# A two-layer gMLP/Fourier and window-attention trunk on eight cores: scratch stores issued by ScalarE, norms and loads moved, the Fourier stage reordered

## The edit

- The stores of `xbo` and `sgo` are issued by ScalarE, right after it has written each buffer, and no longer by SyncE.
- In the first group of stage 1 the norms of the next group stand behind the `v` and `gb` steps, two ahead of each of the first two `ga`, and the turns behind the last two `u`. SyncE's first x load of that set waits until block 4 of w_in has landed.
- The loads of the context are a step of the list (`cxl`) and no longer ahead of it; the context's norms are of their own, ahead of the other steps; the stretches over which part1, part2 and part3 (weight loads of layer 1 among them) are spread begin and end earlier.
- The first block of w_in is loaded after piece 5 of the ada weights (was 3), the other four after piece 7 (was 6).
- Stage 2: `S1` of the next group stands ahead of `S2` and `M2` of the same piece, and the copy of `S1` piece 0 (was piece 3) is VectorE's.
- Stage 3: the first half of the first two tiles' input has a buffer of its own, `ya0`, loaded ahead of stage 2, and the `op` steps of tiles 0 and 1 stand ahead of all rounds.

```diff
--- before.py
+++ after.py
@@ -306,6 +306,7 @@
     b = Map(nc, xd_at, 4096)
     krd = [b.t("krd%d" % i, [128, 256], BF16) for i in range(2)]
     ropeT = [b.t("ropeT%d" % i, [128, 128]) for i in range(3)]
+    ya0 = Map(nc, hTl_at + 2048, 2048).t("ya0", [128, 4, 256], BF16)
     b = rk.again()
     ogT = [b.t("ogT%d" % i, [128, 8, 128], BF16) for i in range(2)]
     qr = [b.t("qr%d" % i, [128, D], BF16) for i in range(2)]
@@ -323,16 +324,18 @@
     def steps_1():
 
 
-        ctx = [("cnorm", 0), ("cnorm", 1), ("cturn", 0), ("cturn", 1), ("cxb", 0), ("cxb", 1), ("cv", 0), ("cv", 1)]
+        ctx = [("cturn", 0), ("cturn", 1), ("cxb", 0), ("cxb", 1), ("cv", 0), ("cv", 1)]
         ctx += [("cgb", g) for g in range(4)]
         for h in range(4):
             ctx += [("cga", h), ("cu", h), ("cmix", h), ("cz", h)]
         ctx += [("cf", g) for g in range(4)]
-        gates = [("adal", (0, cb)) for cb in (8, 9, 10, 11)]
+        gates = [("adal", (0, cb)) for cb in (8, 9, 10, 11)] + [("cxl", 0), ("cxl", 1)]
         part1 = [("ada", (0, cb)) for cb in (8, 9, 10, 11)]
         part1 += [("gx", (0, 0)), ("gx", (0, 1)), ("gc", (0, 0)), ("gc", (0, 1)), ("wol", 0), ("wol", 1)]
+        part1 += [("cnorm", 0), ("cnorm", 1)]
         for k in range(8):
-            part1 += ctx[4 * k:4 * k + 2] + [("wo", k)] + ctx[4 * k + 2:4 * k + 4] + ([("wol", k + 2)] if k < 6 else [])
+            part1 += ctx[4 * k:4 * k + 4] + [("wo", k)] + ([("wol", k + 2)] if k < 6 else [])
+        part1 += ctx[32:]
         for j in range(2):
             part1 += [("co", (j, 0)), ("co", (j, 1)), ("cfin", j)]
         part1 += [("adal", (1, ADA1[0])), ("adal", (1, ADA1[1]))]
@@ -348,15 +351,17 @@
         main = []
         for m in range(8):
             for j in range(4):
-                main += [("xb", 4 * m + j)] + ([("norm", 4 * m + 4 + j)] if m < 7 else [])
+                main += [("xb", 4 * m + j)] + ([("norm", 4 * m + 4 + j)] if 0 < m < 7 else [])
             for j in range(4):
                 main += [("v", 4 * m + j), ("gb", (m, j))]
             for h in range(4):
-                main += [("ga", (m, h)), ("u", (m, h))] + ([("turn", (m + 1, h))] if m < 7 else [])
+                main += [("norm", 4 + j) for j in (2 * h, 2 * h + 1)] if m == 0 and h < 2 else []
+                main += [("ga", (m, h)), ("u", (m, h))] + ([("turn", (m + 1, h))] if 0 < m < 7 else [])
+                main += [("turn", (1, j)) for j in (2 * h - 4, 2 * h - 3)] if m == 0 and h >= 2 else []
                 main += [("mix", (m, h - 1))] if h else []
             main.append(("mix", (m, 3)))
         out, at = [("norm", t) for t in range(4)] + [("turn", (0, h)) for h in range(4)], 0
-        for part, lo, hi in ((gates, 24, 25), (part1, 40, 140), (part2, 142, 206), (part3, 206, 210), (part4, 232, 246)):
+        for part, lo, hi in ((gates, 25, 31), (part1, 40, 132), (part2, 134, 196), (part3, 196, 200), (part4, 232, 246)):
             out += main[at:lo]
             for i in range(lo, hi):
                 out.append(main[i])
@@ -369,8 +374,8 @@
         out = [("S1", (0, i)) for i in range(4)]
         for g in range(5):
             for i in range(4):
+                out += [("S1", (g + 1, i))] if g < 3 else []
                 out += ([("S2", (g - 1, i))] if g > 0 else []) + ([("M2", (g, i))] if g < 4 else [])
-                out += [("S1", (g + 1, i))] if g < 3 else []
         return out
 
     PE_ROUND = (("s13", 4), ("s14", 4), ("op1", 1), ("kTt", 2), ("lo0", 5), ("g0", 2), ("s00", 3), ("s01", 3), ("lo1", 5),
@@ -387,7 +392,9 @@
     def rounds(table):
 
         last = max(lag for _, lag in table)
-        return [(w, r - lag) for r in range(NT + last) for w, lag in table if 0 <= r - lag < NT]
+        out = [(w, r - lag) for r in range(NT + last) for w, lag in table if 0 <= r - lag < NT]
+        early = [s_ for s_ in out if s_[0][:2] == "op" and s_[1] < 2]
+        return sorted(early, key=lambda s_: (s_[1], s_[0])) + [s_ for s_ in out if s_ not in early]
 
     S1, S2 = steps_1(), steps_2()
 
@@ -698,7 +705,8 @@
                     e.wait_ge(*C.at("yh", 3))
                 z = take_z(("op", k, cb))
                 for kk in range(8):
-                    y_ = yh[:, kk - 4, k * 128:(k + 1) * 128] if k < 2 and kk >= 4 else yTg[k // 2 % 2][:, kk, k % 2 * 128:(k % 2 + 1) * 128]
+                    y_ = (yh[:, kk - 4, k * 128:(k + 1) * 128] if k < 2 and kk >= 4 else
+                          ya0[:, kk, k * 128:(k + 1) * 128] if k < 2 else yTg[k // 2 % 2][:, kk, k % 2 * 128:(k % 2 + 1) * 128])
                     i = e.matmul(out=P.f[z][:], lhsT=y_,
                                  rhs=wout[:, kk, cb * 512:(cb + 1) * 512], start=kk == 0, stop=kk == 7)
                 i.then_inc(P.full[z], 1)
@@ -796,11 +804,15 @@
                     e.wait_ge(*C.at("stx", k - 3))
                 e.wait_ge(*P.filled((w, k)))
                 e.copy(out=xbo[k % 3][:], in_=P.f[z][:]).then_inc(P.free[z], 1)
+                e.wait_ge(*P.emptied((w, k)))
+                e.dma_start(out=d_xb.ap()[k * 128:(k + 1) * 128, :], in_=xbo[k % 3][:]).then_inc(*C.landed("stx", k, k % 3))
             elif w == "gb":
                 i = 4 * k[0] + k[1]
                 if i >= 3:
                     e.wait_ge(*C.at("sts", i - 3))
                 silu((w,) + k, sgo[i % 3], 512)
+                e.wait_ge(*P.emptied((w,) + k))
+                e.dma_start(out=d_sgb.ap()[:, k[1], k[0] * 512:(k[0] + 1) * 512], in_=sgo[i % 3][:]).then_inc(*C.landed("sts", i, i % 3))
             elif w in ("ga", "cga"):
                 i = sga_of[w, k]
                 if i >= 2:
@@ -846,7 +858,7 @@
 
 
         for w, (g, i) in S2:
-            if w == "S1" and i < 3:
+            if w == "S1" and i > 0:
                 z, n = P.of((w, g, i))
                 e.wait_ge(*P.filled((w, g, i)))
                 e.copy(out=ap(GT[g], 8 * i, [[32, 2], [64, 64], [1, 8]]), in_=ap(P.f[z], 0, [[512, 2], [1, 64], [64, 8]])
@@ -980,8 +992,10 @@
         n_v = 0
         for w, k in S1:
             if w == "norm":
-                if k > 4 and k % 4 > 0:
+                if 4 < k < 8 or k > 8 and k % 4 > 0:
                     norm(k - 1)
+                if k == 7:
+                    norm(7)
             elif w == "turn":
                 m, kp = k
                 if m >= 2:
@@ -989,7 +1003,7 @@
                 turned((w,) + k, 0, 0, hT[m % 2], (2 * kp, 2 * kp + 1), 512)
             elif w == "v":
                 m, j = k // 4, k % 4
-                if j == 0 and m < 7:
+                if j == 0 and 0 < m < 7:
                     norm(4 * m + 7)
                 if k >= 2:
                     e.wait_ge(*P.emptied(("v", k - 2)))
@@ -1086,7 +1100,7 @@
 
 
         for w, (g, i) in S2:
-            if w == "S1" and i == 3:
+            if w == "S1" and i == 0:
                 z, n = P.of((w, g, i))
                 e.wait_ge(*P.filled((w, g, i)))
                 e.tensor_copy(out=ap(GT[g], 8 * i, [[32, 2], [64, 64], [1, 8]]), in_=ap(P.f[z], 0, [[512, 2], [1, 64], [64, 8]])
@@ -1235,13 +1249,13 @@
             o = e.memset(adab[i][:], 0.0)
         o.then_inc(*C.done("zero", 0))
         e.wait_ge(*C.at("zero", 0))
-        e.wait_ge(*C.at("aw", (0, 3)))
+        e.wait_ge(*C.at("aw", (0, 5)))
         e.dma_start(out=ap(win, 3 * 4096, [[1, 4096]]), in_=d_win0.ap()[:, 3 * 4096:4 * 4096]).then_inc(*C.landed("wl", 3, 3))
         for w, k in S1:
             if w == "norm":
                 rstd("rstd", k, ss[k % 4], "sq")
                 if k == 3:
-                    e.wait_ge(*C.at("aw", (0, 6)))
+                    e.wait_ge(*C.at("aw", (0, 7)))
                     for blk in WIN0[1:]:
                         e.dma_start(out=ap(win, blk * 4096, [[1, 4096]]), in_=d_win0.ap()[:, blk * 4096:(blk + 1) * 4096]
                                     ).then_inc(*C.landed("wl", blk, blk))
@@ -1379,8 +1393,6 @@
         for cb in range(4, 8):
             e.wait_ge(*P.filled(("ada", 0, cb - 4)))
             ada_load(0, cb)
-        for j in range(2):
-            e.dma_start(out=cxt[j][:], in_=d_ctx.ap()[j * 128:(j + 1) * 128, :]).then_inc(*C.landed("cxl", j, j))
         for w, k in S1:
             if (w, k) == ("gb", (7, 3)):
                 for j in range(29, 32):
@@ -1392,19 +1404,16 @@
                         e.dma_start(out=ap(XR[jc], 0, [[1, 4096]], 64 * r2, 64),
                                     in_=bass.AP(d_xb, (32 * r2 + 8 * jc) * 512, [[64 * 512, 64], [1, 4096]])).then_inc(*C.landed("xrl", jc, jc))
             if w == "norm" and k < NT - 4:
+                if k == 0:
+                    e.wait_ge(*C.at("wl", 4))
                 e.wait_ge(*C.at("xn", k))
                 x_load(k + 4)
-            elif w == "xb":
-                e.wait_ge(*P.emptied((w, k)))
-                e.dma_start(out=d_xb.ap()[k * 128:(k + 1) * 128, :], in_=xbo[k % 3][:]).then_inc(*C.landed("stx", k, k % 3))
-            elif w == "gb":
-                i = 4 * k[0] + k[1]
```

(9 more changed lines are left out.)

## The computation

```python
# D=1024, S=4096, ctx 256 tokens; per sample, f32 inputs
for layer in range(2):
    shift, scale, gate = split(silu(c) @ ada_w[layer] + ada_b[layer], 3)      # the same from c_ctx for the context
    h = rms_norm(x, norm_g[layer]) * (1 + scale) + shift
    if layer == 0:                                       # mixer_ab, for x and for ctx
        u, v, g_a, x_b, g_b = split(h @ w_in)            # 5 x 512 columns
        y_a = u * (spatial_w @ layer_norm(v) + spatial_b) * silu(g_a)         # in chunks of 128 tokens, 4 heads
        y_b = real(fft2(x_b, axes=(tokens, 128 channels))) * silu(g_b)        # 4 groups of 128 channels
        y = concat(y_a, y_b) @ w_out
        ctx = ctx + gate_c * y_ctx
    else:                                                # 16 heads of 64, 4 KV heads, window +-128, sink, 2-D rotary
        q, k, v, g = split(h @ w_in)
        o = window_attention(q, k, v, k_ctx, v_ctx, sink)
        y = (o * silu(g)) @ w_out_c
    x = x + gate * y
return rms_norm(x, final_g)
```

## Baseline

| what | value |
|---|---|
| median of 3 runs | 1309.25 us (1307.1 to 1311.41) |
| the profiled execution's own time | 1303.41 us |
| its span | 1301.6 us (the slowest of 8 cores, 1286.8 to 1301.6) |
| PE / DVE / ACT / POOL busy | 1172.0 (90%) / 772.4 (59%) / 621.5 (48%) / 415.1 us (32%) |
| chain that ended last | PE 78%, DMA 8%, DVE 4%, issue 4%, SPq 3%, POOL 2%, ACT 2% |
| HBM | 112.62 MB read, 33.55 MB written |

### Profiler output for the unedited kernel

How to read it: one execution, slowest core, us unless ns; L and a number is a source line. 1 busy time by engine, 2 the same in 40 slices (tenths; PEclk the granted TensorE clock), 3 DMA queues, 4 the chain that set the end, 5 groups by cost and what they waited for, 6 DMA issues and landing times.

```text
span 1301.6 us, 29617 instructions; the slowest of 8 cores (1286.8 to 1301.6 us)
## 1 busy us (share of the span) xinstructions
PE 1172.0 (90%) x9560; PEld 592.2 (45%) x9560; DVE 772.4 (59%) x1444; ACT 621.5 (48%) x828; POOL 415.1 (32%) x513
## 2 busy tenths in 40 slices
PE   2569889999999797589999999999999999999985
PEld 0334345544445356234544445454444544454442
DVE  0124355654345336456777777777777777777763
ACT  1022231322321136035766667676666667676672
POOL 1112143532354210023333423333343433334321
PEclk9989889999999999799999999999999999999997
DMA  9994332416784876500221212121121212112001
GB/s 245 261 224 133 127 110 90 138 41 227 221 279 104 173 178 207 179 21 3 68 70 37 86 52 85 38 76 62 50 72 53 86 36 87 52 52 70 18 34 49
DMA packets 61507, 136.52 MB, mean 105 GB/s; under 512 B 6064, under 2 KB 40240, under 8 KB 55472
## 3 DMA queue, kind: packets, MB, share of 16 engines
q1 hardware_dynamic: 59344, 123.06, 29.9%
q0 software_dynamic: 2016, 11.57, 5.2%
HBM read 112.62 MB, written 33.55 MB: 112 GB/s over the span
## 4 chain that ended last, share of the span: by engine, by line
PE 78%; DMA 8%; DVE 4%; issue 4%; SPq 3%; POOL 2%; ACT 2%; DVEq 0%; POOLq 0%; ACTq 0%
PE p L715 21%; PE p L488 11%; PE p L773 9%; PE p L702 9%; PE p L739 6%; PE p L759 6%; PE p L480 5%; PE p L688 4%; DMA xb_scratch<-s_xbo 4%; DMA s_awst<-ada_w 2%; PE p L501 1%; PE p L455 1%; DMA yT_scratch<-s_ya 1%; DMA s_yTg<-yT_scratch 1%; PE p L464 1%
## 5 line engine op out<-in xcount | busy, mean ns | idle before, releaser
L903 ACT ACTIVATE s_PT<-p 128x1024 bf16<-128x1024 f32 x316 | 310.4, 1026 | 86.4 <-PE p L739 84.8
L715 PE MATMUL p<-s_winc,s_hTl 128*128 128x512 bf16 x1280 | 299.9, 382 | 1.8 <-DVE s_hTl L1141 1.8
L488 PE MATMUL p<-s_hT,s_win 128*128 128x512 bf16 x768 | 181.9, 387 | 12.4 <-ACT s_xbo L798 11.2
L715 PEld LDWEIGHTS p<-s_winc,s_hTl 128*128 128x128 bf16 x1280 | 120.4, 98 | 146.0 <-issue 19.7
L480 PE MATMUL p<-s_win,s_hT 128*128 128x512 bf16 x512 | 125.0, 396 | 17.1 <-DVE s_hT L949 8.6
L1343 POOL TENSOR_TENSOR s_og<-s_on,s_sgl 128x512 bf16<-128x512 f32 x64 | 105.6, 1651 | 61.9 <-DVE s_on L1203 58.6
L773 PE MATMUL p<-s_wo,s_ogT 128*128 128x512 bf16 x512 | 123.9, 387 | 1.4 <-ACT s_ogT L909 1.4
L702 PE MATMUL p<-s_wout,s_yTg 128*128 128x512 bf16 x496 | 118.4, 381 | 6.5 <-DMA s_yTg<-yT_scratch 6.5
L488 PEld LDWEIGHTS p<-s_hT,s_win 128*128 128x128 bf16 x768 | 74.7, 99 | 103.9 <-issue 25.5
L1182 DVE TENSOR_TENSOR s_PT<-s_PT,s_maskb 128x1024 bf16<-128x1024 bf16 x124 | 115.8, 934 | 0.9 <-ACT s_PT L903 0.7
L1332 POOL TENSOR_TENSOR s_qr<-s_ra,s_rb 128x512 bf16<-128x512 f32 x64 | 81.2, 1268 | 74.2 <-DVE s_rb L1161 74.2
(11 more groups left out here) (164 smaller groups left out, 1754.1 us busy)
## 6 DMA issues: line engine op xcount, KB each, us to landing
s_xt<-x SPq DMA_DIRECT2D x32, 512.0 KB, 9.9
s_x1t<-x SPq DMA_DIRECT2D x32, 512.0 KB, 3.5
out<-s_x1t SPq DMA_DIRECT2D x32, 512.0 KB, 2.7
s_awst<-ada_w SPq DMA_DIRECT2D x12, 1024.0 KB, 13.0
s_awstl<-ada_w SPq DMA_DIRECT2D x12, 1024.0 KB, 6.9
s_yTg<-yT_scratch SPq DMA_DIRECT2D x15, 512.0 KB, 4.7
s_win<-w_in_ab POOLq DMA_DIRECT2D x5, 1024.0 KB, 19.9
s_winc<-w_in_c POOLq DMA_DIRECT2D x5, 1024.0 KB, 23.7
```

Source lines behind the costliest of these rows:

```text
L488: i = e.matmul(out=P.f[z][:, 0:nt], lhsT=win[:, blk, k, c * 128:(c + 1) * 128], rhs=h[:, k, :], start=k == 0, stop=k == 7)
L715: i = e.matmul(out=P.f[z][:], lhsT=hT1[k % 2][:, kk, :], rhs=winc[:, blk, kk, :], start=kk == 0, stop=kk == 7)
L903: e.activation(out=PT[i % NP][:], in_=ap(P.f[z], 0, [[1, 1024]]), func=AF.Exp, scale=0.125).then_inc(P.free[z], 1)
```

## Forecast, written ahead of the run

TensorE was taken to bound the kernel from about 100 us on, idling behind transfers at a lower clock where the change acts. Terms 4 + 9 + 8 + 1 - 2 = 20 us less gave 1289 us, range 1277 to 1303.

## Measured

New time over old: 0.9875, so faster.

The time after is 0.9875 of the time before, measured on one chip, 95% interval 0.985 to 0.9899. On 1308.17 us, the median before on that chip, this is 16.4 us less, about 1291.8 us. (The ratio leaves out two disturbed executions after, of 1311.10 and 1474.05 us, that a plain median of its four runs, 1302.41 us, would hold.) In the profiled execution after (1293.73 us, slowest core 1292.0 us) the spans are 1277.0 to 1292.0 us, with a median over the cores of 1284.9 us where it was 1296.7. So the two profiled executions are 9.6 us apart in their slowest cores and 11.8 us in their median cores, less than the 16.4 us of the ratio.

The account below looks back on a forecast made before the run.

Parts of the forecast that it names:

- The mechanism named for the stores: Stage 1, first group: the first xbo store's 17.55 us in the chain read as SyncE held by the norm steps' x loads.
- term for the first group: Stores on ScalarE, norms behind v and gb: about 7 us of waits on xbo and vh go, plus 2 us of clock.
- 2 us set against it for ScalarE's issues: ScalarE's stream: 64 more issues, on an engine busy only 4.36 us of 20, add 2 us.
- The moved lists: Weight loads of layer 1 move with their part of the list; nothing was counted for them.
- Start: Kernel start: a later block of w_in frees bandwidth for ada weights; 4 us of TensorE's longest wait, 20.9 us, go.
- Handover: Into stage 3: early ya0 removes the 6.5 us wait for yTg; early products overlapping the second tile's norm give 1.5 more.
- Fourier order: Stage 2, the Fourier stage: the new order saves 1 us, an estimate without a profile row.
- The strongest rival of the prediction: Delayed w_in and x loads become new waits, ScalarE's stores starve TensorE in all eight groups: 1313 us; chance of slower 0.06.

## Review

### Why the prediction came out as it did

The prediction was 1289 us, 20 us less, and the measured ratio gives 1291.8 us, 16.4 us less. The direction and the sum were near, but the sum is one of errors that cancel, and part of its nearness is luck.

**Main cause.** The stores of xbo and sgo left SyncE. Moved alone in the kernel before, without the rest of the change, they gave 8.2 us (ratio 0.9937, interval 0.9914 to 0.9959). With them put back alone in the changed kernel, it took 0.9965 of the time before, not 0.9875: 11.8 of the 16.4 us. The two sizes come from two places.

The first place is the first groups of the changed kernel. Here a store lands behind what its issuer has queued before it: with the stores on SyncE behind four x loads of 512 KB, the first one took 22.60 us to land; with those four loads issued by ScalarE instead, at the same time, it took 12.13 us, and TensorE's wait of 10.4 to 14.3 us near 89 us went. In the kernel before that wait was 1.8 to 9.3 us. So with the x loads that the change put right ahead of the first stores, the stores' move also keeps the change from making this wait longer, and the 11.8 us are not all time that the kernel before had lost.

The Trainium skill, "DMA: Bandwidth & Descriptors", section "Queues, rings and completion order", says that SyncE and ScalarE each own a row of rings on the same 16 DMA engines, that a ring is consumed in order, and that an engine goes round robin between rows by packets. The traces agree: 22.60 us behind the loads in one queue, 12.13 us beside them. The same page of the Trainium skill, section "Issuing engines are not separate DMA queues", says that issuing from several engines will "only save the time on the sequencer it takes to initiate the DMA"; here it changed the landing by 10.5 us, and the measurement decides.

The second place is the last group of stage 1, where the stores moved alone have nearly all their yield. Its first xbo buffer is needed again by the fourth copy. A store is issued only when its issuer comes to it: in the slowest core before, the buffer was full at 432.73 us and SyncE, at four `ya` stores, issued the store at 437.86 us, and the buffer was in use again 13.1 us later. Over the eight cores of each run (us):

| kernel | full to issue | issue to next use | TensorE's wait on xbo | first xbo copy of the group to the first Fourier product |
|---|---|---|---|---|
| before | 3.2 to 5.4 | 11.6 to 13.1 | 2.4 to 5.9 | 43.0 to 47.0 |
| before, with the stores moved | 0.1 | 10.8 to 12.7 | 0 to 0.4 | 38.8 to 39.3 |
| changed, weight lists back | 0.1 | 12.6 to 13.1 | 0.3 to 0.8 | 39.2 to 39.7 |
| changed, stores back | 3.3 to 9.6 | 1.9 to 2.0 | 0 | 38.8 |
| changed | 0.1 | 4.5 to 7.4 | 0 | 38.8 |

By these rows TensorE waits for what the two times together have above 12.4 us (18.26 us and a wait of 5.86, 14.77 us and a wait of 2.36). The stores' move takes away the first time, the moved weight lists shorten the second, and either of them alone takes the wait away. This is 7.4 us of the median core, 46.2 to 38.8, and undoing one part of the change does not show it.

**The mechanism named for the stores was wrong at the place it was read.** The prediction took the 17.55 us of the first xbo store in the chain of waits for SyncE being held by the norm steps' x loads. The timeline of before has that buffer written by 71.34 us and the store issued at 71.40:

```profile
70.75 0.59 ACT L798 CAST s_xbo<-p 128x512 bf16<-128x512 f32 x1 [36.34 <-PE p L480]
```

```profile
71.40 0.33 SPq L1399 DMA_DIRECT2D xb_scratch<-s_xbo  x1
```

A piece named DMA in the chain runs from the issue to the landing; whoever issued it had already been there. The held issuer was real at the end of stage 1 (5.1 us), behind `ya` stores and not x loads. The prediction also put all these waits into its term for the first group, and most of them lie elsewhere: the longer wait on xbo, 5.9 us, is at 451.7 us, as it noted, and the wait on vh of 4.8 us is at 141.9 us, in the second group. The first group itself, from its first xbo copy to the next group's, became only 1.9 us shorter (medians of the cores, 50.3 and 48.4 us). The term, 9 us with 2 us set against it for ScalarE's issues, was 7 us net; undone it measured 11.8, alone 8.2. The 2 us against it did not show: an issue occupies ScalarE's queue for 0.33 us.

**The moved lists were counted as nothing, and by the ratio they cost some 8 us.** With only the stretches of the weight lists put back the ratio was 0.9814 (0.9741 to 0.9887), about 8.0 us faster than the change, whose interval (0.985 to 0.9899) overlaps. The wait that they cost is on every core. In the slowest core before, the load of the first ada piece of layer 1 was used 9.9 us after its issue, with four products of w_in in between; in the change the xb products ahead of it were done at 284.9 us, SyncE issued the piece at 286.28, right behind an x load that had waited for its norm, and TensorE waits 8.1 to 11.3 us on every core, in the slowest one 10.37:

```profile
285.86 0.33 SPq L1372 DMA_DIRECT2D s_xt<-x  x1
286.28 0.39 SPq L1364 DMA_DIRECT2D s_awstl<-ada_w  x1
```

```profile
295.28 1.93 PE L462 MATMUL p<-s_awstl,s_scd 128*32 128x256 f32 x16 [10.37 <-DMA s_awstl<-ada_w]
```

This is why the 6 to 7 us won by group 2 have vanished at group 8 (+1.6 us). The same move also has a yield, as the Fourier stage takes 42.7 us with it and 50.2 without (medians of the cores): with the lists back, 10.0 us are won at group 8 and only 0.8 are left at the last Fourier product. The kernel without the move still ends 6.9 us earlier in the median core, and where it wins that behind the Fourier stage is not shown. The prediction set no term against the move, and this is its largest error.

**Start, 4 us forecast.** The ada weights did come earlier when the block of w_in no longer shared the DMA engines: 6.2 us at the fifth piece. With the order of before put back, that piece is 5.5 us late, but group 2 only 1.4 us, and the median core ends no later; the ratio moved by 2.9 us in an interval of 11. The reason was right (the block of w_in is needed soon after) and the term looks somewhat large; what is left of it at the end is not shown.

**Handover, 8 us forecast.** The mechanism was right and its size off: 6.5 us of waiting for yTg were to go, and on the cores 6.2 to 8.8 became 2.3 to 3.4, since the first `op` then waits for GpSimd's copy of the second half into yh, which the prediction did not look at. The wait behind it, for the norm of the first tile, fell from 4.7 to 2.3 us, and the one for the second tile rose from 2.9 to 3.7. With the old handover put back, tile 0 is finished 4.4 us later and the ratio rises by 2.7 us, in an interval of 19.

**Fourier order, 1 us forecast.** Nothing of it is shown. The stage takes 42.8 us before and 42.7 after (medians of the cores), and between the cores of one kernel it differs by more, 41.6 to 49.7 us after. No run took this part alone.

**What stays open.** Stores, start and handover, each undone, are worth 11.8, 2.9 and 2.7 us, and the lists -8.0 us: 9.4 of 16.4 us, in intervals of 11 to 19 us. The rest, some 7 us, need not belong to another part: the 7.4 us of the last group come with either the stores or the lists, so undoing one of them loses none of it. The Fourier order, the norms and x loads of the first group and the context's loads were not run alone. Moving the stores alone turned the first group's wait on xbo into one on vh of 5.9 to 8.6 us, behind an x load, and in the full change, with the norms moved too, no wait on vh above 1 us stands between 85 and 100 us: this points to the norms, but is argued and not shown. The strongest rival of the prediction, ScalarE held by its stores in all groups so that TensorE starves, did not come.

### What to carry to other kernels

Try giving small stores that free a buffer a queue of their own, issued by the engine that wrote the buffer: here they then waited neither for the issuer's list nor behind its large loads. When a list of side work is moved, check between each load's issue and its first use how much of the main engine's work is left; here none was left for a load of 9 us. After a kernel wins, undo its parts one at a time: one of these seems to have given back 8 us. But two parts that remove the same wait hide each other in such undoings, so run a part alone in the old kernel as well.

### What was not expected of the hardware

- The time from issue to landing of a 128 KB store depended on what stood in its own queue: 22.60 us behind 2 MB in it, 12.13 us with the same 2 MB in the other one.
- It also depended on something other than its issuer. In the last group, issued by SyncE behind four `ya` stores both times, the store's buffer was in use again 13.1 us after the issue in the kernel before and 1.97 us after it in the changed kernel with the stores back; the DMA engines' share was 0.97 there (438 to 451 us) and 0.64 here (449 to 451 us). Between the two stand the moved weight lists; that it is their load of w_in_c is argued.
- A wait can cost more than its length: in the last group before, TensorE waited 2.4 to 5.9 us on xbo and the stretch was 4.2 to 8.2 us longer than the 38.8 us without the wait, 1.5 to 3.1 us more on each core than the wait; in the slowest core the granted clock was 0.72 between 445 and 455 us and 1.00 just before. In the first group this does not show: the clock between 80 and 100 us went from 0.69 to 1.00 when the two waits there went, but between 100 and 120 us it is 0.97 before and 0.83 after. No run took the clock alone.
